# Two squared-ReLU feed-forwards: the up product with a weight's high part against both parts of the input at once

**Profile.** One profiled execution on the slowest core, in us unless ns is written; L12 is line 12 of the kernel. 1 busy time (PEld: TensorE's weight loads), 2 busy tenths in 40 slices (PEclk: granted clock), 3 DMA queues, 4 the chain that ended last, 5 costly groups with the idle time before them and its releaser, 6 DMA issues.

```text
span 2687.0 us, 50312 instructions
## 1 busy us (share of the span) xinstructions
PE 2601.6 (97%) x22418; PEld 1880.3 (70%) x22418; DVE 1270.4 (47%) x1992; ACT 821.9 (31%) x1231; POOL 53.9 (2%) x39
## 2 busy tenths in 40 slices
PE   8999999989999999999999999999999999989998
PEld 6889998968333333333333666799999987778998
DVE  3677777555101101101101497656555576665554
ACT  2534335453100000000000312534444453332443
POOL 0000000000000000000000000000000000141000
PEclk9999999999999999999999999999999999999999
DMA  9867767637899999999999432554555441003650
GB/s 376 327 242 298 291 246 288 249 122 304 329 385 420 420 420 421 420 420 420 421 420 421 191 122 99 199 228 168 201 188 179 167 144 61 1 19 118 259 189 32
DMA packets 95200, 686.91 MB, mean 256 GB/s; under 512 B 10624, under 2 KB 11776, under 8 KB 11904
## 3 DMA queue, kind: packets, MB, share of 16 engines
q1 hardware_dynamic: 94400, 681.35, 64.1%
q10 hardware_dynamic: 576, 2.26, 0.2%
HBM read 682.52 MB, written 1.05 MB: 254 GB/s over the span
## 4 chain that ended last, share of the span: by engine, by line
PE 82%; DVE 6%; DMA 5%; SPq 3%; ACT 3%; issue 1%; POOL 0%; DVEq 0%; ACTq 0%
PE ps L548 38%; PE ps L2286 15%; PE ps L968 13%; PE ps L2311 5%; DMA ring<-W 4%; PE ps L848 3%; SPq L4118 3%; PE ps L561 2%; PE ps L2314 2%; PE ps L1771 1%; DMA AR<-W 1%; PE ps L814 1%; PE ps L2294 1%; DVE FR L920 1%; ACT AR L1966 0%
## 5 line engine op out<-in xcount | busy, mean ns | idle before, releaser
L2286 PE MATMUL ps<-AR 128*32 128x512 f32 x2520 | 404.4, 593 | 11.1 <-DMA AR<-W 5.7
L548 PE MATMUL ps<-FR,FR 128*128 128x256 f32 x3120 | 388.7, 284 | 1.3 <-DVE FR L920 0.8
L548 PEld LDWEIGHTS ps<-FR,FR 128*128 128x128 f32 x3120 | 380.2, 192 | 3.3 <-issue 2.7
L920 DVE TENSOR_TENSOR FR<-ring,FR 128x2048 fp32r<-128x2048 f32 x129 | 294.1, 2291 | 142.9 <-ACT FR L904 142.8
L968 PE MATMUL ps<-FR,FR 128*128 128x256 f32 x2832 | 349.1, 283 | 0.0
L2406 DVE TENSOR_TENSOR AR<-AR,ps 128x256 f32<-128x256 f32 x70 | 29.6, 423 | 675.1 <-ACT AR L2369 359.4
L2286 PE MATMUL ps<-ring,AR 128*32 128x512 f32 x1960 | 344.4, 592 | 3.5 <-DMA ring<-W 2.2
L968 PEld LDWEIGHTS ps<-FR,FR 128*128 128x128 f32 x2832 | 343.8, 192 | 0.0
L904 ACT ACTIVATE FR<-ring 128x2048 fp32r<-128x2048 f32 x129 | 244.2, 1906 | 99.3 <-PE ps L968 81.2
L2286 PEld LDWEIGHTS ps<-AR 128*32 128x32 f32 x2520 | 110.4, 110 | 220.7 <-issue 218.4
L2369 ACT ACTIVATE AR<-ps 128x256 f32<-128x256 f32 x70 | 27.0, 386 | 654.0 <-PE ps L2286 654.0
(11 more groups left out here) (517 smaller groups left out, 3509.8 us busy)
## 6 DMA issues: line engine op xcount, KB each, us to landing
ring<-W SPq DMA_DIRECT2D x457, 1024.0 KB, 7.0
AR<-W SPq DMA_DIRECT2D x189, 1024.0 KB, 24.2
XT<-XIN ACTq DMA_DIRECT2D x2, 1024.0 KB, 8.6
cst<-CS SPq DMA_DIRECT2D x1, 1843.0 KB, 19.1
out<-XT SPq DMA_DIRECT2D x4, 256.0 KB, 2.2
sml<-SM SPq DMA_DIRECT2D x1, 970.5 KB, 15.2
cst<-CS ACTq DMA_DIRECT2D x1, 144.5 KB, 7.7
sml<-SM ACTq DMA_DIRECT2D x1, 16.0 KB, 5.2
```

Source lines behind the costliest of these rows:

```text
L548: ins = g.matmul(out, l, r, **kw)
L920: g.tensor_tensor(lo, src, hi.bitcast(F32), SUB).then_inc(*s.done(self.x + ".lo", i, frees=sl))
L2286: ins = g.matmul(bank.ap[group(i), :], mo.hg[e % 2][:, 4 * h + k, group(t)], w[n][:, k, :], start=j == 0 and k == 0, stop=j == 1 and k == ...
```

**Timings so far.**

| | before |
|---|---|
| time, median of 3 runs | 2693.82 us (2689.04 to 2694.53) |
| profiled execution, its own time | 2688.8 us |
| span in that profile | 2687.0 us |
| PE busy | 2601.6 us (97%) |
| PE weight loads busy | 1880.3 us (70%) |
| VectorE busy | 1270.4 us (47%) |
| ScalarE busy | 821.9 us (31%) |
| share of the chain that ended last: PE | 82% |
| of it L548 (up products and most others) | 38% |
| of it L968 (down products) | 13% |

**Reference program.**

```python
x = x + gt2 * squared_relu_mlp(modulate_2(rms_norm(x, norm2_g[i]), sh2, sc2), mlp_w1[i], mlp_w2[i])
if not last:
    ...
    ctx = ctx + mods_c[5] * squared_relu_mlp(modulate_2(rms_norm(ctx, norm2_g[i]), mods_c[3], mods_c[4]),
                                             mlp_w1[i], mlp_w2[i])
# squared_relu_mlp(h, w1, w2): square(relu(h @ w1)) @ w2
```

**Patch.** In rounds 1 to 15, for each contraction step, the high part of the weight is multiplied with the high and the low part of the input in one product of 512 columns into a whole PSUM bank: columns 0 to 255 collect high x high, columns 256 to 511 high x low. The low part of the weight adds low x high to columns 0 to 255 in a 256-column product. Round 0 keeps 256-column products, in the new layout of the bank. Each half of 128 hidden rows now has its own bank, so an up product takes two banks instead of one. ScalarE copies the upper 256 columns of each bank to SBUF in place of the ReLU, VectorE adds the lower 256 to them from PSUM (two instructions per round), and one VectorE instruction does the ReLU and the square. The input's high and low part become one tensor.

```diff
-            m_ = memory(6 + 2 * q_, 6144 if q_ else 1088, (PARTS * SLOT, PARTS * SLOT, 8 * T_, 8 * T_, 1536, 1536))
+            m_ = memory(6 + 2 * q_, 6144 if q_ else 1088, (PARTS * SLOT, PARTS * SLOT, 16 * T_, 1536, 1536))
...
+        def up_wide(g, pair, hs, c0, out):
+            v = [x.rearrange("p (k c) -> p k c", k=8)[:, :, c0:c0 + 128] for x in pair]
+            for k in range(8):
+                g.matmul(out[:, :], v[0][:, k, :], hs[:, :, k, :], start=k == 0, stop=False, skip_group_check=True)
+                ins = g.matmul(out[:, 0:256], v[1][:, k, :], hs[:, 0, k, :], start=False, stop=k == 7, skip_group_check=True)
+            return ins
...
-                        b = counts.take(p + ".up", n)
-                        s.wait_emptied(b).wait_ge(p + ".lo", i)
+                        b = [counts.take(p + ".up", n, h) for h in range(2)]
+                        s.wait_emptied(b[0]).wait_emptied(b[1]).wait_ge(p + ".lo", i)
...
                             for h in range(2):
-                                ins = up3(g, w.pair(i), hs, h * 128, b.ap[:, h * 256:h * 256 + 256])
-                            ins.then_inc(*s.done(p + ".used", i))
+                                ins = up_wide(g, w.pair(i), hs, h * 128, b[h].ap)
+                                ins.then_inc(*(s.done(p + ".used", i) if h else s.done(p + ".up_ps", n)))
...
-                        g.activation(m.hid[n % 2], pair2(counts.bank(p + ".up", n)), ACT.Relu).then_inc(*s.done(p + ".relu", n, empties=(p + ".up", n)))
+                        for h in range(2):
+                            s.wait_ge(*((p + ".used", m.at[f"m{q}_1", n]) if h or r == 0 else (p + ".up_ps", n)))
+                            if n >= 2:
+                                s.wait_ge(p + ".d_lo", n - 2)
+                            g.activation(m.half[n % 2][:, h, :], counts.bank(p + ".up", n, h)[:, 256:512], ACT.Copy).then_inc(*s.done(p + ".half", n, h))
...
-                        s.wait_ge(p + ".relu", n)
-                        g.tensor_tensor(x, x, x, MUL).then_inc(*s.done(p + ".hid", n))
+                        for h in range(2):
+                            s.wait_ge(p + ".half", n, h)
+                            g.tensor_tensor(x[:, h, :], m.half[n % 2][:, h, :], counts.bank(p + ".up", n, h)[:, 0:256], ADD).then_inc(
+                                *s.done(p + ".sum", n, h, empties=(p + ".up", n, h)))
+                        s.own().scalar_tensor_tensor(out=x, in0=x, scalar=0.0, in1=x, op0=MAX, op1=MUL).then_inc(*s.done(p + ".hid", n))
```

More of the change, by code:

```diff
@@ L2914, in program @@
             T_ = 512 - 256 * q_
-            m_ = memory(6 + 2 * q_, 6144 if q_ else 1088, (PARTS * SLOT, PARTS * SLOT, 8 * T_, 8 * T_, 1536, 1536))
+            m_ = memory(6 + 2 * q_, 6144 if q_ else 1088, (PARTS * SLOT, PARTS * SLOT, 16 * T_, 1536, 1536))
             ml[q_].fr = m_.fr[0:2]
-            ml[q_].HS = m_.fr[2:4]
-            ml[q_].d = [x[:, :].rearrange("p (r k t) -> p r k t", r=3, k=2) for x in m_.fr[4:6]]
+            ml[q_].HS = m_.fr[2][:, :].rearrange("p (x k t) -> p x k t", x=2, k=8)
+            ml[q_].d = [x[:, :].rearrange("p (r k t) -> p r k t", r=3, k=2) for x in m_.fr[3:5]]
             ml[q_].hid = [m_.get(512, "p (k t) -> p k t", k=2) for _ in range(2)]
+            ml[q_].half = ml[q_].hid
             ml[q_].names = []
@@ L2926, in mlp_pairs @@
         def mlp_pairs(q):
-            return tuple(x[:, :].rearrange("p (k t) -> p k t", k=8) for x in ml[q].HS)
+            return ml[q].HS[:, 0, :, :], ml[q].HS[:, 1, :, :]
         def mlp_ready(s, q):
@@ L2935, in odd_ready, with up_wide_by_k @@
             return lambda h, k: s.wait_ge("res", f"m0.down{h}", k)
+        def up_wide(g, pair, hs, c0, out):
[4 more added lines that the diff above has]
+            return ins
+        def up_wide_by_k(g, s, x, h, hs, parts):
+            for k in range(9):
+                if k < 8:
+                    s.wait_ge("norm.h", x, k, h)
+                    for pair, c0, out, _ in parts:
+                        for j in range(2):
+                            v = pair[j].rearrange("p (k c) -> p k c", k=8)[:, k, c0:c0 + 128]
+                            g.matmul(out[:, 0:256], v, hs[:, 0, k, :], start=k == 0 and j == 0, stop=False, skip_group_check=True)
+                if k:
+                    s.wait_ge("norm.lo", x, k - 1, h)
+                    for pair, c0, out, signal in parts:
+                        v = pair[0].rearrange("p (k c) -> p k c", k=8)[:, k - 1, c0:c0 + 128]
+                        ins = g.matmul(out[:, 256:512], v, hs[:, 1, k - 1, :], start=False, stop=k == 8, skip_group_check=True)
+                        if k == 8 and signal is not None:
+                            ins.then_inc(*signal())
         def mlp_pe(g, s, q, bg, gate=None):
@@ L2943, in mlp_pe @@
             for c in range(T // 256):
-                hs = [x[:, :, c * 256:c * 256 + 256] for x in mlp_pairs(q)]
+                hs = m.HS[:, :, :, c * 256:c * 256 + 256]
                 for r in range(17):
@@ L2948, in mlp_pe @@
                         i = w.next()
-                        b = counts.take(p + ".up", n)
-                        s.wait_emptied(b).wait_ge(p + ".lo", i)
+                        b = [counts.take(p + ".up", n, h) for h in range(2)]
+                        s.wait_emptied(b[0]).wait_emptied(b[1]).wait_ge(p + ".lo", i)
                         if r == 0:
-                            up3_by_k(g, s, p, c, hs, [
-                                (w.pair(i), 0, b.ap[:, 0:256], True, None),
-                                (w.pair(i), 128, b.ap[:, 256:512], False, lambda: s.done(p + ".used", i))])
+                            up_wide_by_k(g, s, p, c, hs, [(w.pair(i), 0, b[0].ap, None), (w.pair(i), 128, b[1].ap, lambda: s.done(p + ".used", i))])
                         else:
                             for h in range(2):
-                                ins = up3(g, w.pair(i), hs, h * 128, b.ap[:, h * 256:h * 256 + 256])
-                            ins.then_inc(*s.done(p + ".used", i))
+                                ins = up_wide(g, w.pair(i), hs, h * 128, b[h].ap)
+                                ins.then_inc(*(s.done(p + ".used", i) if h else s.done(p + ".up_ps", n)))
                     if n == 1 and q == 0:
@@ L2995, in mlp_act @@
                         w.act(g, s, 2)
-                        s.wait_ge(p + ".used", m.at[f"m{q}_1", n])
-                        if n >= 2:
-                            s.wait_ge(p + ".d_lo", n - 2)
-                        g.activation(m.hid[n % 2], pair2(counts.bank(p + ".up", n)), ACT.Relu).then_inc(*s.done(p + ".relu", n, empties=(p + ".up", n)))
+                        for h in range(2):
[3 more added lines that the diff above has]
+                            g.activation(m.half[n % 2][:, h, :], counts.bank(p + ".up", n, h)[:, 256:512], ACT.Copy).then_inc(*s.done(p + ".half", n, h))
                         s.wait_ge(p + ".hid", n)
```

**Effect.** Change in run time: +0.14%.

| | before | after |
|---|---|---|
| time, median of 16 runs | 2694.0 us (2687.4 to 2699.9) | 2697.8 us (2696.3 to 2703.1) |
| ratio, with its 95% interval | 1 | 1.0014 (1.0008 to 1.0021) |
| profiled execution, its own time | 2688.8 us | 2697.4 us |
| span in that profile | 2687.0 us | 2695.6 us |

The account below looks back on a forecast made before the run. The prediction took TensorE to bound both feed-forwards: 2693.8 us, less 7.2 for merged pairs, plus 1 for waits at pass starts, about 2687.6, rounded below to 2687 us; range 2679 to 2693 us in 8 of 10 cases.

Parts of the forecast that it names:

- TensorE bounds the rounds and the rest is hidden in them: Both feed-forwards: TensorE busy without a gap; VectorE's added 1 us or so per 11.5 us round fits in its free time.
- a merged pair saves 10 ns, 7.2 us for 720 pairs: Changed rounds of both feed-forwards: one 512-column product takes 230 ns, two of 256 columns 240 ns; 7.2 us gained in all.
- the longer chain that was said to be hidden: Low part of hidden rows, needed by the down product about 8.6 us later: a chain longer by 1 us is hidden.
- the start of a pass waits once, and that 1 us will do for it: Start of a pass, few banks free: an up product may wait once for the new additions; 1 us allowed in all.
- the gain lies on the path that sets the end, with nothing lost elsewhere: Both feed-forwards: all 7.2 us saved lie on the path that sets the end; what is added lies beside it.
- The way to the slower side that was named: Up products wait every round for VectorE's addition: 0.5 us in 45 rounds, end 2709 us; slower by over 0.2% given 0.06.

**Why the prediction was wrong.**

The prediction was 2687 us, 7 us faster; measured were 2697.8 us against 2694.0.

**Main cause.** One wait that the change made, at the start of the first feed-forward, cost 6.8 us, more than all that the wide products gained. An up product now takes two PSUM banks, and a bank is free only when VectorE has added its two halves. At the second up product, of the eight banks, the preceding part of the layer (the mixer) still held four and a modulation sum one, so three were left: it needed a bank of the first up product. VectorE's addition stood behind eight residual updates (3.22 us) and a weight split (2.28 us). TensorE idled for 4.04 us, the granted clock fell to 1.2 GHz behind that, and the up product took 8.40 us in place of about 5.65. With the four banks given back one step earlier, and nothing else changed, the first pass was 6.78 us shorter and the kernel took 2691.7 us; a wait of 4.40 us at the same place, put alone into the kernel before, made it 2700.7 us. The granted clock was 0.50 from 1785 to 1790 us, right behind the idle stretch. The Trainium skill (TensorE: Matmul & The Clock Gate, What's actually happening) says that a gate sets the array's clock by how busy the array has been; the trace agrees.

**Second cause.** The shorter instruction stream made the odd layer, which lies between the two feed-forwards and which the change does not touch, about 3.4 us longer. In the odd layer's small matmuls TensorE waited twice, 1.6 us, for nothing that the profile names; the low clock behind it took up to 1.8 us more. Two runs show that the place of the instructions in the stream decides. With the banks given back early the odd layer took 341.26 us; with 217 idle instructions in the first feed-forward besides, the waits vanished, it took 338.04 us, and the kernel 2688.7 us. With 38 idle instructions in the kernel before, the same waits came up before the same matmuls, the odd layer took 341.21 us, and the kernel 2698.7 us against 2695.0 (ratio 0.9999 to 1.0023). On the pages, 178 instruction packets of 16.4 KB became 172 for the queue that falls with TensorE's stream, and from the end of the first wait to the end of the second TensorE has 256 instructions, in each of the three traces that have the waits. The Trainium skill (Runtime: NRT & Kernel Launch, Instruction fetch mechanics) says that instructions come in blocks of 16 KiB, 256 instructions each, by the sequencer's own DMA queue, and that crossing a border is mostly hidden. The packets' size and the 256 agree; the two waits, if they stand at borders, were not hidden. What TensorE waited for there is not shown: no row names the releaser, and in all six waits the last packet had ended 0.4 to 1.0 us before TensorE stopped. By these times a packet still moving is not it; that TensorE went on 1.3 to 1.6 us after each packet's end would fit a delay behind the transfer, which no run tests.

**Step by step.**

- That TensorE bounds the rounds and the rest is hidden in them: right but for the first pass. Apart from its start, no wait of over 1.2 us came up in the feed-forwards.
- That a merged pair saves 10 ns, 7.2 us for 720 pairs: right for each pair, but not all of it reached the time. The second pass of the first feed-forward fell by 2.22 us and the second feed-forward by 2.35, each with 240 pairs: 9.3 and 9.8 ns. The first pass gained only 1.0 us once the wait was gone; it then has 2.3 us of short waits, all on splits, where the kernel before has 1.2. One of them, of 0.7 us, is the first down product waiting for the low part of its hidden rows, the longer chain that was said to be hidden.
- That the start of a pass waits once, and that 1 us will do for it: this is the step that failed. The wait was foreseen, its size not: it took 4.04 us, and with the low clock behind it 6.8 us. It was guessed from the length of the additions themselves, where it is set by all that VectorE has in its queue ahead of them; and the clock behind it was left out. The wait could be read from the trace of before: the first addition could not come ahead of the residual and the split, and the split ended there at 1784.3 us, 3.7 us after the second up product had begun at 1780.6.
- That the gain lies on the path that sets the end, with nothing lost elsewhere: also wrong, by the 3.4 us in the odd layer. Nothing in the prediction dealt with it.
- The way to the slower side that was named, an up product waiting in every round for VectorE's addition behind a weight split, did not happen. Its mechanism did, once, at the start of the first pass.

Put together, against an odd layer of 337.8 us, as in two runs that leave the first feed-forward's products as they were (wide products in the second alone, 337.63 us, and one added wait, 337.89): +5.8 in the first pass, -2.2, +3.3, -2.35, in sum +4.5 us; measured were +3.8 (2.2 to 5.7 by the interval). With the banks early and the 217 idle instructions, so without both losses, the change gains about 6 us: 0.9977 (0.9966 to 0.9989).

**What to carry to other kernels.**

When a change lets another engine free a buffer, or takes two where one was taken, go to the place with the fewest free buffers, here the start of a stage, and count what stands in that engine's queue ahead of the freeing instruction. An idle stretch of 4.0 to 4.4 us on TensorE here cost 2.5 to 2.7 us more through the clock. When a stage that a change does not touch becomes longer, compare its waits with those of before: here two waits on nothing that the profile names came and went with the place of its instructions in the stream, and some idle instructions ahead of it showed that.

**What the runs showed of the hardware.**

One wait of 4.0 to 4.4 us on TensorE left the next up product at 1.2 GHz for most of its length: 8.3 to 8.4 us in place of 5.65 to 5.8. And 38 instructions that hold nothing up, put into the first feed-forward of the kernel before, made the odd layer behind it some 3.4 us longer than in two runs with that feed-forward's products in their old places (341.21 against 337.63 and 337.89 us), while 217 in the changed kernel with the banks given back early made it 3.2 us shorter (341.26 to 338.04 us). The two waits that came and went with this end 256 TensorE instructions apart, and each ends 1.3 to 1.6 us after the transfer of an instruction packet of 16384 bytes has ended.
